# Projection of the output gate spread over the doubling of the inverse, in pieces of two k-steps

## The edit

The weight blocks of a turn come in the order F, Q, VF, Gq, Gk, Gv, Z, Gz. VF, Gq and Gk move up by one place on TensorE. The decay products GR, the transposes KT and the products KK and QK are done before the head's output OH. Z's 48 matmuls are cut into eight pieces of two k-steps; one stands behind the first products of levels 0 to 2 of the doubling and one behind the second products of levels 0 to 4. Z's two groups get PSUM banks 6 and 7. ScalarE and VectorE follow this order; the splits of the last two blocks move into the doubling and behind it. No arithmetic is added or left out.

```diff
+WEIGHT_ORDER = (0, 1, 3, 4, 5, 6, 2, 7)
...
-    jobs = pair("F", "Q", "Z") + level(0) + level(1) + pair("VF") + level(2) + level(3) + pair("V")
-    jobs += pair("Gq", "KL", "AF", "DS", "Gk", "GR")
-    jobs += [(("OH", g), 6 + g) for g in range(NG)] + [(("Gv", 0), None)]
-    jobs += pair("NH", "KT") + [(("Gv", 1), 7)] + pair("KK")
-    jobs += [(("QK", g), 6 + g) for g in range(NG)]
+    jobs = pair("F", "Q", "VF") + level(0) + level(1) + pair("Gq") + level(2) + level(3) + pair("V")
+    jobs += pair("Gk", "KL", "GR", "AF", "DS") + [(("Gv", 0), None)] + pair("KT", "KK", "QK")
+    jobs += [(("OH", g), 6 + g) for g in range(NG)] + [(("Gv", 1), None)] + pair("NH")
+    jobs += [(("Z", g), 6 + g) for g in range(NG)]
...
@@ ScalarE
                     for l in range(4):
                         solve_out(l)
                     t.wait("conv", 9)
                     t.done(A(tmp["v"], conv["v"], ACT.Tanh, scale=0.5), "thc")
                     solve_out(4)
-                    split(8)
+                    project_out("Z", "thZ", H["lf"], ACT.Tanh, scale=0.5)
                     solve_out(5)
                     project_out("WT", "nw", NW, scale=-1.0)
+                    split(8)
...
@@ VectorE
+                    conv_silu(0)
+                    for j in range(1, TAPS):
+                        conv_tap(1, j)
...
                     t.wait("elast", 1)
+                    conv_silu(1)
                     for c in range(NC):
...
-                    conv_silu(0)
-                    for j in range(1, TAPS):
-                        conv_tap(1, j)
...
-                    conv_silu(1)
-                    split(7)
...
-                    for l in range(6):
+                    for l in range(5):
                         solve_merge(l)
                         if l < 3:
                             conv_tap(2, l + 1)
                         if l == 3:
                             conv_silu(2)
+                            split(7)
...
+                    for g in range(NG):
+                        silu(g, "zh", H["zh"], H["lf"], "Z")
+                    solve_merge(5)
...
+                        if c == CPG:
+                            split(8)
...
@@ TensorE, in solve(l)
                             t.done(last, "pP")
+                            if g == 1 and l < 3:
+                                z_part()
...
                                 t.done(last, "pX")
+                                if g == 1:
+                                    z_part()
...
-                    for b, (n_, free) in enumerate((("F", "thF"), ("Q", "qhat"), ("Z", "zh"))):
+                    for b, (n_, free) in enumerate((("F", "thF"), ("Q", "qhat"), ("VF", "vf"))):
...
-                        project(3, "VF", g, "vf")
+                        project(3, "Gq", g, "rawq")
...
-                        project(4, "Gq", g, "rawq")
+                        project(4, "Gk", g, "rawk")
...
-                    for g in range(NG):
-                        project(5, "Gk", g, "rawk")
...
+                    project(5, "Gv", 0, "rawv")
+                    t.wait("c2", 2)
+                    turned("KT", "kdec", conv["k"])
+                    products("KK", "at", conv["k"], conv["k"])
+                    products("QK", "qkd", conv["k"], conv["q"])
                     t.wait("att", 10)
...
+                    project(5, "Gv", 1, "rawv")
...
+                    zparts = iter([(g, k) for g in range(NG) for k in range(0, KD, 2)])
+
+                    def z_part():
+
+                        g, k = next(zparts)
+                        if k == 0:
+                            t.wait("wlo", 7)
+                            zbank[g] = job(("Z", g), "zh", g + 1)
+                        last = part(6, g, zbank[g], [k, k + 1])
+                        if k == KD - 2:
+                            t.done(last, "pZ")
```

More of the change, by code:

```diff
@@ L313, in load @@
             def load(head, b):
-                sp.dma_start(W[:], a["w_proj"][bass.ds(head, 1), :, b].rearrange("h p k c -> p (h k) c"))\
+                sp.dma_start(W[:], a["w_proj"][bass.ds(head, 1), :, WEIGHT_ORDER[b]].rearrange("h p k c -> p (h k) c"))\
                     .then_inc(S.sem["w"], 16)
@@ L503, in _ @@
                     t.wait("cum", 1)
-                    project_out("Z", "thZ", H["lf"], ACT.Tanh, scale=0.5)
+                    project_out("VF", "vf", H["lf"])
                     decays(2)
@@ L518, in _ @@
                     t.done(A(H["kl"][:], H["d1"][:], ACT.Exp, scale=-1.0), "EL")
-                    t.wait("zh", 2)
-                    project_out("VF", "vf", H["lf"])
+                    project_out("Gq", "rawq", raw["q"], off=HALO)
+                    first_tap(0)
                     split(5)
                     project_out("V", "v", H["v"])
[L523 to L526, removed]
                     t.wait("conv", 3)
@@ L530, in _ @@
                     first_tap(1)
+                    project_out("KL", "klt", KLT)
                     project_out("GR", "egr", EGR, ACT.Exp)
-                    split(7)
+                    split(6)
                     t.wait("c2", 1)
@@ L535, in _ @@
                         t.done(A(gs(QSQ, g), gs(conv["q"], g), ACT.Square, scale=P * EPS ** 0.5), "sqc")
-                    t.wait_last("outh")
-                    for g in range(NG):
-                        t.wait("pOH", g + 1)
-                        t.done(A(gs(H["o"], g), ps[6 + g][:], ACT.Copy), "oh")
-                        t.done(A(gs(H["kh"], g), ps[6 + g][:], ACT.Square), "sqh")
                     t.wait("conv", 6)
@@ L546, in _ @@
                     copies(0, "rawv", raw["v"][:, HALO:HALO + GRP], bank_at[("Gv", 0)][:], need="pGV")
[L548 to L551, removed]
                     for g in range(NG):
@@ L554, in _ @@
                         t.done(A(gs(KSQ, g), bank_at[("KT", g)][:], ACT.Square), "ksq")
+                    t.wait_last("outh")
+                    for g in range(NG):
+                        t.wait("pOH", g + 1)
+                        t.done(A(gs(H["o"], g), ps[6 + g][:], ACT.Copy), "oh")
+                        t.done(A(gs(H["kh"], g), ps[6 + g][:], ACT.Square), "sqh")
+                    use(LN_EXP)
                     t.wait("kss", 2)
@@ L558, in _ @@
                     t.done(A(KN[:, K_HR], KN[:, K_HR], ACT.Exp, scale=0.5, bias=col(COL_HALF)), "khr")
+                    for g in range(NG):
+                        t.wait("pNH", g + 1)
+                        t.done(A(gs(H["kh"], g), bank_at[("NH", g)][:], ACT.Ln, scale=1.0 / P, bias=col(COL_EPS)), "lnh")
                     for g in range(NG):
@@ L569, in _ @@
                     solve_out(4)
-                    split(8)
+                    project_out("Z", "thZ", H["lf"], ACT.Tanh, scale=0.5)
                     solve_out(5)
                     project_out("WT", "nw", NW, scale=-1.0)
+                    split(8)
                     t.wait("kw", 3)
+                    t.wait("zh", 2)
                     for c in range(NC):
@@ L768, in _ @@
                     level(1)
-                    for g in range(NG):
-                        silu(g, "zh", H["zh"], H["lf"], "Z")
                     level(2)
@@ L787, in _ @@
                         conv_tap(0, j)
+                    conv_silu(0)
+                    for j in range(1, TAPS):
+                        conv_tap(1, j)
+                    for g in range(NG):
+                        t.wait("egr", g + 1)
+                        t.done(V.tensor_tensor(c4(gs(DM, g)), c4(bank_at[("GR", g)][:]), per_chunk(GC[:, KGC], g),
+                                               ALU.subtract), "dm")
                     for g in range(NG):
@@ L823, in _ @@
                     t.done(V.tensor_scalar(KN[:, K_NW], KN[:, K_W], -1.0, None, ALU.mult), "kw")
+                    t.wait("kw", 4)
                     for g in range(NG):
@@ L828, in _ @@
                         t.done(V.tensor_tensor(c4(gs(KDEC, g)), kt, per_chunk(GC[:, KKD], g), ALU.mult), "kdec")
-                    t.wait("kw", 4)
                     for g in range(NG):
@@ L836, in _ @@
                         t.done(last, "at")
+                    for g in range(NG):
+                        t.wait("pQK", g + 1)
+                        t.done(V.tensor_tensor(gs(QKD, g), bank_at[("QK", g)][:], gs(DECT, g), ALU.mult), "qkd")
+                    for g in range(NG):
                         t.wait("eye", g + 1)
@@ L852, in _ @@
                                               raw[n_][:, HALF:HALF + HALO])
[L853 to L862, removed]
+                    for g in range(NG):
+                        t.wait("pVT", g + 1)
+                        t.wait("khr", 1)
+                        t.done(V.tensor_tensor(c4(gs(RV, g)), c4(bank_at[("VT", g)][:]),
+                                               per_chunk(KN[:, K_HR], g), ALU.mult), "rv")
+                    for g in range(NG):
+                        silu(g, "zh", H["zh"], H["lf"], "Z")
```

(17 more changed lines are left out.)

## What the kernel has to compute

```python
def gated_head_rmsnorm(o, z, w, n_heads):
    ...
    y = oh * lax.rsqrt(jnp.mean(oh * oh, axis=-1, keepdims=True) + NORM_EPS) * w.astype(jnp.float32)
    zh = z.astype(jnp.float32).reshape(b, s, n_heads, -1)
    return (y * jax.nn.silu(zh)).reshape(b, s, -1)
...
    sol = lax.linalg.triangular_solve(a_mat, rhs, left_side=True, lower=True, unit_diagonal=True)
...
        hn = rmsnorm(h, norm_mix_w[l])
        proj = hn @ w_in[l]
        hq, hf, hi, hg, gqkv, gz, ga, gb = jnp.split(proj, offsets, axis=-1)
        o_hg = hgrn2_mixer(hq, hf, hi, lower_bounds[l])
        o_hg = gated_head_rmsnorm(o_hg, hg, hgrn_onorm_w[l], HG_HEADS)
```

## Baseline

| what | before |
|---|---|
| median of three executions | 2413.75 us |
| the profiled execution's time | 2411.33 us |
| its span | 2409.7 us |
| TensorE matmul busy | 2094.8 us (87%) |
| VectorE busy | 1529.1 us (63%) |
| ScalarE busy | 1137.0 us (47%) |
| GpSimd busy | 381.9 us (16%) |
| mean granted clock of TensorE | 0.91 of full speed |
| the three matmuls of a projection's k-step (L907, L908, L909), 1024 each | 420.0, 403.7, 404.3 us |

### Profiler output for the unedited kernel

The page is one execution under the profiler, slowest core; times in us unless marked ns, Lnnn a source line. Parts: engine busy times, 40 slices in busy tenths (PEclk is TensorE's granted clock), DMA queues, the critical chain, the costliest instruction groups (busy, mean ns, idle before and its releaser), DMA issues. The chain is left out here.

```text
span 2409.7 us, 46754 instructions
## 1 busy us (share of the span) xinstructions
PE 2094.8 (87%) x16154; PEld 1674.7 (69%) x16154; DVE 1529.1 (63%) x2561; ACT 1137.0 (47%) x1829; POOL 381.9 (16%) x364
## 2 busy tenths in 40 slices
PE   5989979899879899798998599956999999999950
PEld 4877868778758778687787388845777777666630
DVE  5674655746566646557366366775777776766657
ACT  5444534544354445345343323313666665555546
POOL 0201102011002021020110000002333332222200
PEclk9989979899789799798897799977999999999975
DMA  3101101011111011010110454425999999999969
GB/s 111 44 28 45 36 20 53 28 36 45 44 64 36 28 45 36 19 54 21 38 42 15 165 166 141 146 105 234 360 367 362 361 369 365 354 353 352 343 228 369
DMA packets 96444, 362.85 MB, mean 151 GB/s; under 512 B 18480, under 2 KB 34992, under 8 KB 71728
## 3 DMA queue, kind: packets, MB, share of 16 engines
q1 hardware_dynamic: 68656, 293.59, 33.7%
q0 software_dynamic: 20736, 41.99, 4.5%
q10 hardware_dynamic: 6912, 25.17, 2.6%
HBM read 327.12 MB, written 67.11 MB: 164 GB/s over the span
## 5 line engine op out<-in xcount | busy, mean ns | idle before, releaser
L907 PE MATMUL ps<-hT_hi,W_hi 128*128 128x512 f32 x1024 | 420.0, 410 | 15.4 <-issue 15.4
L909 PE MATMUL ps<-hT_hi,W_lo 128*128 128x512 f32 x1024 | 404.3, 395 | 1.1 <-issue 1.1
L908 PE MATMUL ps<-hT_lo,W_hi 128*128 128x512 f32 x1024 | 403.7, 394 | 0.0
L1792 DVE TENSOR_TENSOR e_w_lo<-e_wgu,e_w_hi 128x1024 fp32r<-128x1024 f32 x192 | 230.3, 1222 | 139.0 <-ACT e_w_hi L1738 130.8
L1738 ACT ACTIVATE e_w_hi<-e_wgu 128x1024 fp32r<-128x1024 f32 x192 | 198.0, 1056 | 188.0 <-DMA e_wgu<-in_w_up 101.7
L1855 PE MATMUL e_gu<-e_w_hi,e_x_hi 128*128 128x512 f32 x512 | 226.8, 443 | 10.2 <-DVE e_x_lo L1799 10.2
L907 PEld LDWEIGHTS ps<-hT_hi,W_hi 128*128 128x128 f32 x1024 | 196.2, 192 | 54.8 <-issue 20.4
L909 PEld LDWEIGHTS ps<-hT_hi,W_lo 128*128 128x128 f32 x1024 | 195.0, 190 | 44.5 <-issue 2.7
L908 PEld LDWEIGHTS ps<-hT_lo,W_hi 128*128 128x128 f32 x1024 | 196.0, 191 | 34.2
L1857 PE MATMUL e_gu<-e_w_hi,e_x_lo 128*128 128x512 f32 x512 | 201.4, 393 | 0.0
L1856 PE MATMUL e_gu<-e_w_lo,e_x_hi 128*128 128x512 f32 x512 | 200.6, 392 | 0.0
(11 more groups left out here) (366 smaller groups left out, 4272.3 us busy)
## 6 DMA issues: line engine op xcount, KB each, us to landing
e_wgu<-in_w_gate SPq DMA_DIRECT2D x48, 1024.0 KB, 9.4
e_wgu<-in_w_up SPq DMA_DIRECT2D x48, 1024.0 KB, 20.5
e_wd<-in_w_down SPq DMA_DIRECT2D x48, 1024.0 KB, 15.3
W<-in_w_proj SPq DMA_DIRECT2D x65, 512.0 KB, 3.7
k_wgu<-in_w_gate SPq DMA_DIRECT2D x16, 1024.0 KB, 9.0
k_wgu<-in_w_up SPq DMA_DIRECT2D x16, 1024.0 KB, 19.9
k_wd<-in_w_down SPq DMA_DIRECT2D x16, 1024.0 KB, 14.7
c_y<-tmp_y SPq DMA_DIRECT2D x16, 1024.0 KB, 15.5
```

The costliest lines, as they stand in the source:

```text
L907: mm(out, l_hi, r_hi, start=(k == 0), stop=False)
L908: mm(out, l_hi, r_lo, start=False, stop=False)
L909: return mm(out, l_lo, r_hi, start=False, stop=(k == KD - 1))
L1792: V.tensor_tensor(by_gate(part_of(w_lo, q)), raw_part(i, q), by_gate(part_of(w_hi, q)).bitcast(F32), ALU.subtract).then_inc(E["wlo"], 1)
```

## Forecast, written ahead of the run

TensorE was taken to bound the projection and VectorE the doubling. Per turn, 10.9 saved, 4.5 added in the doubling, 3 regained by clock and 3 of new waits gave 6.4 us, 51 for eight: 2362 us, range 2320 to 2403.

## Measured

New time over old: 0.9766, so faster.

The changed kernel takes 2357.29 us (median of 4, 2353.25 to 2359.49) against 2412.86 us for the kernel before, timed beside it: a ratio of 0.9766 with a 95% interval of 0.9735 to 0.9797. That is 2.3% or 56 us faster.

The account below looks back on a forecast made before the run.

Parts of the forecast that it names:

- Minus 10.9 us in front: Projection stretch of each turn: TensorE sets the pace, so taking out the gate block's 48 matmuls saves 10.9 us per turn.
- Plus 3 us of new waits, at the key's transposes and at the starting matrix: Front half of the turn: with less filler, TensorE waits for VectorE's key convolution and starting matrix, 3 us per turn.
- Plus 4.5 us in the doubling: Doubling: three levels with two pieces take 4.3 to 4.4 instead of 3.54 us, two hold one; 4.5 us added.
- Minus 3 us for the clock behind the doubling: Stretch after the doubling, at about half clock: pieces keep the clock up, giving back some 3 us per turn.
- the forecast's upper bound: Stretch after the doubling: the most a kept-up clock could give back, near 5 us per turn.
- The way to a slower kernel: Doubling stays at clock 0.50, pieces cost 2.7 us each, waits add 3 us: near 2460 us; chance of slower 0.10.

## Review

### Why the prediction was right

The cause of the result, outright: output gate block Z, 48 matmuls or 10.9 us per turn, left a stretch where TensorE had no idle time and went into the doubling of the inverse, where it had some. A kernel in the same new order that still projects Z in one piece ahead of the doubling took 2392.49 us. Against it the front of each turn is 11.1 us shorter (86.36 and 97.46 us) and everything from the doubling on is 6.2 us longer, so 4.9 us per turn or 38 of the 58 us of span are won by the move. The remaining 20 us come from the new order alone. The medians, taken on different occasions, put the two shares nearer to halves.

The forecast was 2362 us, and 2357.29 were measured. The direction, the place and the main term were right. Two other terms of the sum were off by 2.6 us per turn each, in opposite directions, and cancelled; that the total of 6.4 us per turn came so near to the measured 7.1 is luck to that extent.

- **Minus 10.9 us in front.** Right. TensorE sets the pace there; the block's 48 matmuls at 0.227 us were its price. With Z put back ahead of the doubling that part of the turn is 11.1 us longer (97.46 against 86.36).
- **Plus 3 us of new waits, at the key's transposes and at the starting matrix.** Mis-sized. The front lost 10.55 us and not 7.9, so of this there was almost nothing, 0.35 us. The new order did the reverse: the kernel before waited 2.12 us at level 0, the first level of the doubling, for VectorE's transpose of the second group's starting matrix, and with the products KK and QK ahead of the head's output that wait is gone. With the new order alone the kernel took 2392.49 us against 2418.27 us, and level 0 went from 4.37 to 2.74 us. I had priced the reordering as a cost only.
- **Plus 4.5 us in the doubling.** Mis-sized: levels 0 to 4 grew by 7.05 us on average. Where the forecast had 4.3 to 4.4 us for a level with two pieces, level 2 took 4.56 us and level 1 5.02 in the mean. Level 3, with one piece, got no longer: 3.73 us in the sixth turn at a clock of 1.00, and 3.72 before. The surplus is at level 0, 10.42 us: TensorE waits 4.14 us for two copies that stand on ScalarE behind the norm's functions, a table load, a copy, a tap and a weight split. TensorE's own norm products set off that queue; before, the doubling started 12.0 us after them, and now it starts 1.8 us after them. With the two copies moved ahead of the table load, alone, the kernel took 2325.47 us, 32 us less by the medians and 27 us by the turns. The forecast looked for the limit of a level at VectorE alone.
- **Minus 3 us for the clock behind the doubling.** Right in kind and somewhat small. The three parts behind level 4 fell by 1.45, 1.31 and 0.85 us, 3.6 together, although one piece of 1.36 us now stands in the first of them. That makes close to 5 us, the forecast's upper bound, if all of it is the clock, which no run shows apart from the new order of VectorE's steps there; and the 0.85 us are in the recurrence, which the forecast had not counted. The granted clock was 0.50 behind levels in which TensorE was busy 11 of 19 us, and it is 0.94 in the doubling and 1.00 behind it now.
- **The way to a slower kernel**, TensorE idling ahead of the doubling and every piece at half clock, happened at one piece in eight in the sixth turn, and at up to a half of the next one in others: behind the 4.14 us wait the granted clock is 0.56 in the 3.9 us that follow, and the matmuls of that piece stand 0.43 us apart.

The Trainium skill, "TensorE: Matmul & The Clock Gate", section "Wait — 56ns, not 53.3ns?", gives 426.7 ns from start to start of matmuls of 512 columns at 1.2 GHz and 215.7 ns at 2.4 GHz. This case's trace agrees with the first (0.43 us) and is a little above the second (0.227 us in the projection, where each matmul has a weight load of its own).

Is the clock itself the gain? Not by itself. With Z ahead and useless k-steps in the eight places the mean clock was 0.947, as in the changed kernel, but the time was 2397.00 us, no better than the 2392.49 us without them. What pays is that, with the clock that they hold up, 24 matmuls fit behind the first product of the doubling at next to no cost (50.0 us with them, 50.5 without), and that in the changed kernel they are useful ones. The second half of the block did not fit at no cost: with only half of Z moved the kernel took 2328.88 us, less than with all of it. Part of that is the ScalarE wait, which is gone there too, as half of Z stands between the norm's products and the doubling; how much of the second half would fit with both that wait and the later one for the bank removed was not tried.

### What to carry to other kernels

Work moved out of a full stretch is worth its own time at the place it leaves; its price is set by the room at the place where it goes, and that room is read from a level's idle time at the clock which the filler itself will bring about. Work that is moved away may also have covered something: find what the engine on the other side of the next hand-over has in its queue, and what sets that queue off. Here TensorE itself started a ScalarE queue of 7.6 us, and with only 1.8 us of its own work left behind that start it waited 4.14 us a turn; two copies moved ahead in that queue won another 23 to 32 us, about half of what the whole change had won. Try the reordering without the move as well: here a third to a half of the gain needed no move at all.

### What the runs showed of the hardware

A switch of ScalarE's tables took 1.28 us all told in the changed kernel: the instruction before it ends at 926.26, the load starts at 926.28, and the next one starts at 927.57. The Trainium skill, "ScalarE: Activation LUTs", section "What ACT_TABLE_LOAD costs", states 1283 ns for the load and a further 1380 ns of drain; the first agrees with the row, the second is not to be seen in it, and the measurement decides. The same page, section "Table sets: the hidden batching unit", says that a copy is in every set; the kernel with level 0's copies ahead of the switch relies on that, and the move costs no further table load: both kernels have 64.

A higher mean clock is no sign of a faster kernel: 0.947 with spare matmuls and 0.916 without came to 2397.00 and 2392.49 us.
